# A mixer's tile loop in a hybrid encoder step: the next tile's score products, masks and first inverse level placed between the output averages, and dt loaded with the first group

## The edit

1. `dt_in` moves from the second load group to the first (5 and 7 DMAs become 6 and 6). PE and DVE wait for the first group alone ahead of the front's `sums`; the second is waited for at `h_att` (PE) and at the front's step `yc` (DVE, which reads the gate).
2. SP issues the first group of tile i+2 when PE's `y_rwkv` and DVE's last `wkv` of tile i are done, ahead of the wait for DVE's `y_rwkv`.
3. The next tile's `mt`, `n_off`, `q2`, `nt` (PE), `mt_pt`, `t_off`, `t0`, `qi2`, `nt_qt` (DVE) and `u_off`, `u0`, `lev2` to `lev32` (POOL, `lev2` now first) become steps of the front: they stand between the averages of the tile before. Score banks change from 6, 0, 1 to 5, 4, 0; the averages use banks 7 and 2.
4. The body then begins with `tu2`; `keys`, `bonus`, `h_att`, `h_keys` and the front's sums are placed between the levels, each one level later than before. On DVE, `front_seg` comes behind `qi16` and with `front_scores`.
5. The front's `yc_inter` comes behind `rhs1`, and `yc_intra`, `yc_sum`, `yc` behind `sa1`; they stood together ahead of `rhs1`. `yd_ln`, `yd_rms` come ahead of `yb_square`.

No arithmetic is added or taken away, and the number of matmuls is the same.

The diff, cut to its core (the lists of names in `STEPS` follow the code and are left out):

```diff
-        IN_LOADS, LOADS = 5, 7
+        IN_LOADS, LOADS = 6, 6
...
             def tile(i, j, more):
                 at_tile(i)
-                sync.wait_ge(*v_s.at("y_rwkv"))
-                settle()
                 if more:
                     sync.wait_ge(*pe_s.at("y_rwkv"))
+                    sync.wait_ge(*v_s.at(f"wkv{NCH - 1}"))
                     settle()
                     load_in(i + 2, j)
+                sync.wait_ge(*v_s.at("y_rwkv"))
                 sync.wait_ge(*v_f.before())
...
                     sync.wait_ge(stored, i * 16 + 16)
-                    settle()
-                    sync.wait_ge(*pe_s.at("h_keys"))
                     settle()
                     load(i + 2, j)
...
+            def head_first():
+
+                pool.wait_ge(*v_f.at("mt_pt"))
+                level(2)
+                for r in rows:
+                    mul(g_f, uinv[r], mt_pt[r, :, :, 0:L], bc(bc(c["up1"][r, :], 1, PAIRS), 1, NCH), f"u_off{r.start}")
+                for r in rows:
+                    mul(g_f, uinv[r], uinv[r], bc(bc(c["eye"][r, :], 1, PAIRS), 1, NCH), f"u0{r.start}", ALU.add)
+
+            def head_levels():
+                for n in c["levels"][2:]:
+                    level(n)
...
                 pool.wait_ge(*a_s.at("yd_copy"))
                 mul(g_s, yd[:, :, :], yd[:, :, :], bc(gains[:, 1, :], 2, TT), "yd_gain")
+                if more:
+                    head_first()
                 pool.wait_ge(*a_s.at("yb_square"))
                 mul(g_s, yb[:, :, :], yb[:, :, :], bc(kvec[:, 3, :], 2, TT), "yb_gain")
                 if more:
-                    front_square()
+                    head_levels()
...
+            def head_scores(j):
+
+                pe.wait_ge(*v_f.at("ssd_state"))
+                settle()
+                scores(5, bneg[j], j).then_inc(*pe_f.did("mt"))
+                by_head(4, lambda hh, q, k: chunk(kr[j][halves[hh], q, 0, :], k), chan(bneg[j]), L).then_inc(*pe_f.did("n_off"))
+
+            def head_level():
+
+                pe.wait_ge(*g_f.at(f"lev2_{rows[-1].start}"))
+                pe.wait_ge(*v_f.at("t0"))
+                settle()
+                for k in range(NCH):
+                    of_chunk(6, 0, lev[2], tinv, k).then_inc(*pe_f.did(f"q2_{k}"))
+
+            def head_nt(j):
+
+                pe.wait_ge(*a_f.at("yc_ln"))
+                settle()
+                scores(0, khat[j], j).then_inc(*pe_f.did("nt"))
...
+                pe.wait_ge(*g_f.at(f"u0{rows[-1].start}", 1))
+                pe.wait_ge(*v_f.at("nt_qt", 1))
+                pe.wait_ge(*a_s.before())
+                settle()
+                tu_level(2)
+
+                by_head(3, chan(rv[j]), eye, HEAD)
+                by_head(4, chan(bneg[j]), eye, HEAD)
+                by_head(5, chan(khat[j]), eye, HEAD).then_inc(*pe_s.did("keys"))
+                q_level(4)
+                mm(ps[:, 0, 0:4 * TT], c["headones"][:, :], flat(rk[j])).then_inc(*pe_s.did("bonus"))
+                tu_level(4)
...
-                q_level(4)
-                tu_level(4)
+                tu_level(8)
                 if more:
-                    ready(pe, jn, nn)
                     in_ready(pe, jn, nn)
                     front_sums(jn, True)
-                q_level(8)
+                q_level(16)
                 if more:
                     front_head_sums(jn, True)
-                tu_level(8)
-                q_level(16)
+                tu_level(16)
                 if more:
                     front_cb(jn)
-                tu_level(16)
...
+                if more:
+                    head_scores(jn)
                 pe.wait_ge(*a_s.at("yd_copy"))
-                pe.wait_ge(*v_s.at(f"wkv{NCH - 1}"))
                 settle()
-                mm(ps[:, 1, 0:4 * TT], c["headmean"][:, :], flat(yd2))
+                mm(ps[:, 7, 0:4 * TT], c["headmean"][:, :], flat(yd2)).then_inc(*pe_s.did("yd_ms"))
                 pe.wait_ge(*a_s.at("yb_copy"))
                 settle()
-                mm(ps[:, 6, 0:4 * TT], c["headmean"][:, :], flat(yb)).then_inc(*pe_s.did("yb_mean"))
+                mm(ps[:, 2, 0:4 * TT], c["headmean"][:, :], flat(yb)).then_inc(*pe_s.did("yb_mean"))
+                if more:
+                    pe.wait_ge(*a_s.at("yd_ln"))
+                    head_level()
                 pe.wait_ge(*a_s.at("yb_square"))
                 settle()
                 mm(ps[:, 2, 0:4 * TT], c["headmean"][:, :], flat(yb2)).then_inc(*pe_s.did("yb_var"))
+                if more:
+                    head_nt(jn)
...
+                        if more and k == NCH - 1:
+                            if stage == "rhs":
+                                front_inter()
+                            else:
+                                front_yc(jn, nn)
...
-                    if more and k == 0:
-                        front_yc(jn)
                 if more:
                     front_ssd_state()
+                    head_inverse()
 
                 vec.wait_ge(*pe_s.at("yb_mean"))
-                btt(yb[:, :, :], yb[:, :, :], four(6), SUBTRACT, "yb_centred")
-
-                vec.wait_ge(*a_s.at("yd_rms"))
+                btt(yb[:, :, :], yb[:, :, :], four(2), SUBTRACT, "yb_centred")
+                if more:
+                    head_level()
+                    head_nt()
+
+                vec.wait_ge(*a_s.at("yb_rstd"))
```

More of the change, by code:

```diff
@@ L1230 @@
         'pe': [
-            'mt', 'n_off', 'nt', 'keys', 'bonus', 'q2_0', 'h_att', 'tu2_0', 'h_keys', 'q4_0', 'tu4_0', 'q8_0',
-            'tu8_0', 'q16_0', 'tu16_0', 'h_kv', 'rhs0', 'sa0', 'kv0', 'h_out', 'y_rwkv', 'yb_mean', 'yb_var',
+            'tu2_0', 'keys', 'q4_0', 'bonus', 'tu4_0', 'h_att', 'q8_0', 'h_keys', 'tu8_0', 'q16_0', 'tu16_0',
+            'h_kv', 'rhs0', 'sa0', 'kv0', 'h_out', 'y_rwkv', 'yd_ms', 'yb_mean', 'yb_var',
         ],
         'vector': [
[2 rows of a table removed]
+            'qi4_0_0', 'qi4_0_64', 'b_key0', 'b_key64', 'bonus_v', 'qi8_0_0', 'qi8_0_64', 'att_own0', 'att',
@@ L1560, in ready @@
             eng.wait_ge(loaded[j], n * 16 * LOADS + 16 * LOADS)
-        def fronts_done(eng, me):
-            for s in front_steps:
-                if s is not me:
-                    eng.wait_ge(*s.before())
         @block.sync
@@ L1747, in body @@
             def body(j, n, more):
-                fronts_done(act, a_f)
-                act.wait_ge(*pe_s.at("keys"))
-                for r in rows:
-                    b(v_tok[r].rearrange("p c q v -> p (c q v)"), ps[r, 3, 0:NCH * 256], ACT.Copy, f"v_tok{r.start}")
-                    b(k_key[r].rearrange("p c q v -> p (c q v)"), ps[r, 5, 0:NCH * 256], ACT.Copy, f"k_key{r.start}")
                 def level(m):
@@ L1762, in body @@
                 level(2)
+                act.wait_ge(*pe_s.at("keys"))
+                for r in rows:
+                    b(v_tok[r].rearrange("p c q v -> p (c q v)"), ps[r, 3, 0:NCH * 256], ACT.Copy, f"v_tok{r.start}")
+                    b(k_key[r].rearrange("p c q v -> p (c q v)"), ps[r, 5, 0:NCH * 256], ACT.Copy, f"k_key{r.start}")
+                level(4)
                 act.wait_ge(*pe_s.at("h_keys"))
@@ L1949, in body @@
-                by_head(5, chan(khat[j]), eye, HEAD).then_inc(*pe_s.did("keys"))
-                pe.wait_ge(*v_s.at(f"t_off{rows[-1].start}"))
-                settle()
-                mm(ps[:, 0, 0:4 * TT], c["headones"][:, :], flat(rk[j])).then_inc(*pe_s.did("bonus"))
-                def of_chunk(bank, at, left, right, k):
-                    for h in range(HEADS):
-                        hh, q = h % 2, h // 2
-                        last = mm(ps[hrows[hh], bank + k, at + q * L:at + (q + 1) * L],
-                                  left[hrows[hh], k, q, :], right[hrows[hh], k, q, :])
-                    return last
@@ L2253, in bank_mats, with qi_level @@
                     return ps[r, bank, 0:NCH * 4 * width].rearrange("p (m t) -> p m t", t=width)
[L2255 to L2265 removed]
+                def qi_level(m):
+                    for k in range(NCH):
+                        vec.wait_ge(*pe_s.at(f"q{m}_{k}"))
+                        for r in rows:
+                            qi_of(btt, m, k, r, f"qi{m}_{k}_{r.start}")
+                qi_level(4)
                 vec.wait_ge(*pe_s.at("keys"))
```

200 lines of the change are left out of this document (100 added, 100 removed), and 15 rows, old and new, of the table STEPS.

## The program it belongs to

```python
# RWKV-7: a recurrence over tokens, then a norm per head (width 64), then the bonus
S = S * w_t + sa * (kk_t * a_t) + v_t * k_t          # sa = S @ -kk_t ; y_t = S @ r_t
m = mean(y); var = mean((y - m) ** 2)                # over the head
y = (y - m) * rsqrt(var + eps) * ln_g + ln_b + bonus
# Mamba-2 SSD: chunk scores from cumsum(dt * A), y = scores @ x + inter-chunk part, rms_norm over 512 channels
# HGRN2: chunked attention and state, rms_norm per head
```

## Baseline

| | us |
|---|---|
| median of 3 runs (lowest, highest) | 3781.03 (3768.44, 3786.89) |
| the profiled execution, its own time | 3779.5 |
| its span in the trace | 3777.7 |
| PE busy in the span | 3241.9 (86%) |
| DVE, ACT, POOL busy | 1600.5, 913.2, 314.0 |

### One profiled run, no edit

One profiled execution on the slowest core, in us unless ns is written; L12 is line 12 of the kernel. 1 busy time (PEld: TensorE's weight loads), 2 busy tenths in 40 slices (PEclk: granted clock), 3 DMA queues, 4 the chain that ended last, 5 costly groups with the idle time before them and its releaser, 6 DMA issues. The chain is left out here.

```text
span 3777.7 us, 72832 instructions
## 1 busy us (share of the span) xinstructions
PE 3241.9 (86%) x30816; PEld 2811.6 (74%) x30816; DVE 1600.5 (42%) x2516; ACT 913.2 (24%) x1767; POOL 314.0 (8%) x402
## 2 busy tenths in 40 slices
PE   3899999999999988867787777777757699969998
PEld 2799999999999975556676766666644388858887
DVE  5476555565244422334344434434421332234443
ACT  2276544432122210012221221222210211121111
POOL 4000000000000000121211211211220000000000
PEclk9999999999999989978888888989976899989999
DMA  4011222222552253332322322232233143341221
GB/s 104 16 45 43 95 91 88 92 88 71 64 93 91 93 207 139 136 88 67 93 54 54 84 76 54 74 86 54 62 104 125 42 133 115 113 170 51 67 67 56
DMA packets 401267, 325.21 MB, mean 86 GB/s; under 512 B 92560, under 2 KB 367249, under 8 KB 399985
## 3 DMA queue, kind: packets, MB, share of 16 engines
q1 hardware_dynamic: 374272, 304.16, 27.4%
q0 software_dynamic: 4608, 16.78, 1.1%
q10 hardware_dynamic: 22128, 0.35, 0.3%
HBM read 192.77 MB, written 128.48 MB: 85 GB/s over the span
## 5 line engine op out<-in xcount | busy, mean ns | idle before, releaser
L1114 PE MATMUL in_ps<-in_hT_high,in_w_high 128*128 128x420 f32 x2080 | 751.3, 361 | 9.1 <-DVEq L802 9.1
L1114 PE MATMUL in_ps<-in_hT_high,in_w_low 128*128 128x420 f32 x2080 | 735.6, 354 | 0.0
L1114 PE MATMUL in_ps<-in_hT_low,in_w_high 128*128 128x420 f32 x2080 | 735.1, 353 | 0.0
L1114 PEld LDWEIGHTS in_ps<-in_hT_high,in_w_high 128*128 128x128 f32 x2080 | 392.0, 188 | 33.4 <-issue 27.6
L1114 PEld LDWEIGHTS in_ps<-in_hT_low,in_w_high 128*128 128x128 f32 x2080 | 391.6, 188 | 12.7 <-issue 6.3
L1114 PEld LDWEIGHTS in_ps<-in_hT_high,in_w_low 128*128 128x128 f32 x2080 | 391.8, 188 | 6.7
L2136 DVE TENSOR_TENSOR mixp_qi<-mixp_ps,mixp_eye 128x256 f32<-128x256 f32 x160 | 67.9, 425 | 288.0 <-PE mixp_ps L1808 286.6
L1708 ACT ACTIVATE mixp_tu_inv<-mixp_ps 128x512 f32<-128x512 f32 (+1 forms) x160 | 88.7, 554 | 377.6 <-PE mixp_ps L1808 376.2
L2947 PE MATMUL mixo_ps<-mixo_w_high,mixo_y_high 128*128 128x512 f32 x512 | 158.7, 392 | 18.3 <-DVE mixo_w_low L2923 18.3
L1808 PE MATMUL mixp_ps<-mixp_triu,mixp_dt_in 128*64 128x128 f32 (+1 forms) x512 | 74.8, 349 | 104.3 <-DMA mixp_dt_in<-dts 104.3
L2947 PE MATMUL mixo_ps<-mixo_w_high,mixo_y_low 128*128 128x512 f32 x512 | 158.7, 391 | 0.0
(11 more groups left out here) (592 smaller groups left out, 6022.2 us busy)
## 6 DMA issues: line engine op xcount, KB each, us to landing
pc<-in_outs SPq DMA_DIRECT2D x270, 208.0 KB, 2.0
in_w_tile<-in_w_in_dram SPq DMA_DIRECT2D x52, 512.0 KB, 4.1
mixp_rw_in<-pc SPq DMA_DIRECT2D x16, 1024.0 KB, 6.4
mixo_y_in<-yt SPq DMA_DIRECT2D x16, 1024.0 KB, 6.1
mixp_gate_io<-pc SPq DMA_DIRECT2D x48, 256.0 KB, 3.3
mixp_hg_in<-pc SPq DMA_DIRECT2D x16, 768.0 KB, 6.8
yt<-mixp_gate_io SPq DMA_DIRECT2D x16, 768.0 KB, 5.4
pc<-in_full SPq DMA_DIRECT2D x8, 1040.0 KB, 6.1
```

Source lines behind the costliest of these rows:

```text
L1114: last = pe.matmul(o, left(a, k), right(b, k), start=p is passes[0], stop=p is passes[-1])
```

## On the chip

Change in run time: -4.2%.

| | before | after |
|---|---|---|
| median of 4 runs each (lowest, highest), us | 3778.26 (3768.44, 3786.89) | 3619.52 (3616.35, 3624.33) |
| span of the profiled execution | 3777.7 | 3614.6 |

The ratio is 0.9582 (95% interval 0.9554 to 0.9609): the changed kernel is 4.2% faster. The forecast was 3592, in a range of 3540 to 3660: right in sign, mechanism and range, with 24 us too much of a gain in the span.

A forecast was written before the change was run, and what follows sets the result against it. PE's idle time, first its wait for dt_in, was taken to bound the mixer. A tile: 38.8 + 17.3 + 1 = 57.1, plus 2.7 for the turn, 59.8 instead of 72.86; 183 and 4 less gave 3592, range 3540 to 3660.

The forecast's parts named there:

- The wait for dt: PE's wait for dt_in ahead of the front's sums, 5.2 us a tile, goes, with 1.7 for the clock.
- The wait has to go before anything else counts: The dt_in wait counts from the tile's end, so whatever else is saved early in a tile is given back there.
- Head on PE, tail, levels: PE from y_rwkv on: tu2 from 11.1 us, sums asked for at 26.7, tu32 ends at 38.8 instead of 50.0.
- Rival (a): The tail becomes a chain over four engines, head not hidden: 9.0 us a tile saved, 3653; chance 0.17.
- rhs and the clock behind it: Tile's second half: PE's 3.05 us idle for rhs becomes some 0.6, 2.45 gained, and 2.5 for the clock.
- The loop's turn: Every second tile, between nt and tu2: the turn's idle time and lower clock stay, 5.4 us, 2.7 a tile.
- Last tile: Tile 15, whose head now lies in tile 14's tail, gains up to 5.1 us, taken as 4.
- POOL against DVE's output steps: lev8 to lev32 beside DVE's six output steps: cost 0 to 2.8 us a tile, taken as 0, hidden by bonus.
- (b): Rival: PE is filled, 54 us a tile, 18.9 less, 3515; needs a loop turn costing nothing; chance 0.12.
- (c): Rival: slower, the clock falls with a fuller PE, 33 us more a tile, 4240; chance 0.03.
- (d): Rival: the DMA wait isn't gone, as the first group lands after 26.7 us; 3676; chance 0.05.

The follow-up runs named there:

- the run without the loads: Changed kernel with parts 1 and 2 undone (dt last in the second group, SP waiting for DVE's y_rwkv first): 3766.9 us, ratio 0.9983.
- laid out, with the group late: Changed kernel, tiles 0 to 13 without a loop on PE, DVE, ACT, POOL, second load group behind PE's tu8: 3558.0 us; with lev8 to lev32 behind y_ssd 3535.9.
- rounds of four: Changed kernel with 4 tiles in a round of the hardware loop instead of 2: 3606.9 us, ratio 0.9566.
- the last kernel: Changed kernel without the tile loop, second load group late, nt in banks 3 and 4, POOL's lev8 to lev32 behind DVE's y_ssd: 3520.9 us, ratio 0.9315.

## Looking back

### Why the prediction was right, and where its sizes were off

- **The wait for dt.** Right: it goes in every middle tile; the first group landed 10.7 us behind `y_rwkv` (forecast 12), and PE asked at 26.3 (forecast 26.7). But the term is not 5.2 plus 1.7 a tile: alone it gives 53 us and not 97. 30 us of the wait had covered time in which PE's instructions came in, and the clock gave back 13 and not 24. "The wait has to go before anything else counts" is what the run without the loads shows: 8 us left of 159.
- **Head on PE, tail, levels.** Right to half a microsecond up to `tu32` in the tile without a turn, from zero at 2078.20: `tu2` from 11.1 (11.1), the sums at 26.3 (26.7), `tu32` ends at 38.5 (38.8). The next `y_rwkv` ends at 57.9 (57.1). PE's wait ahead of `tu2` is 1.76 (1.4), at `tu32` 1.41 (1.3). Rival (a) did not come: DVE kept up.
- **rhs and the clock behind it.** The wait fell from 2.2 to 0.6 a tile, as forecast on the mean. The clock's share is 1.5 a tile instead of 2.5; 54 us in all instead of 69.
- **The loop's turn, the term that was mis-sized.** "This stays": 5.4 a turn, taken over from the kernel before. In the changed kernel six tiles behind a turn take 65.7 on the mean and six without 58.1, a difference of 7.6 (8.8 in the two tiles shown above). Of the 7.6, 2.4 are longer busy time at the lower clock, where the forecast had 2.6, and 5.2 are idle time, where it had 2.85. What is over is the new gap in `h_keys`, 2.6 on the mean, which the sum put at nothing. Six turns by 65.7 - 62.5 are 19 of the 30 us that the 14 tiles are above the forecast (61.91 against 59.8); 6 come from the six straight tiles, 1.0 each over 57.1, and 4 from the loop's first tile and the laid-out fourteenth. With the second group moved, the turn costs 62.9 - 57.7 = 5.2, the 5.4 of the forecast: the step that failed is that the turn would stay what it was while the loads moved beside it. A wait that I removed had been the fetch's cover, and I named no cover for it. One tile of the kernel before shows the cover at work: a gap of 2.35 marked "issue" ends at 2251.68, right ahead of the wait for dt, and the wait is 2.26 there and 3.8 to 4.6 in the other five behind a turn.
- **Last tile.** PE's last work of the mixer ends 6.9 us earlier behind the 14 tiles (66.7 before, 59.8 now), instead of 4.
- **POOL against DVE's output steps.** Bounds 0 and 2.8, value 0. DVE ended at 17.15; the forecast had 17.9 with the steps one by one and 15.1 apart. Here the Trainium skill's rule (SBUF — State Buffer, SBUF: two separate sides) is borne out: the steps with two SBUF inputs took 1.33 to 1.75 us beside POOL and 0.68 without it. That it costs nothing held for PE's semaphores, since `bonus` did hide it, but not for the time: laid out, with the group late, it cost 22 us, by way of the store as read above. Whether it costs as much in the changed kernel's loop was not run.
- **Rivals (b), (c), (d).** The granted clock rose to 0.96, against (c); the first group came in time, against (d). (b) at 3515 needed a turn that costs nothing: with edits that the forecast did not have, laid out and with DVE's steps and the load groups in order, the kernel took 3520.9.

Open: what decides whether a late packet stops PE. In the loop of two a packet is late beside the second group in tiles with and without a turn, but PE stops in `h_keys` behind a turn alone; laid out and in rounds of four it stops at other places, in some tiles and not in others.

### What to carry to other kernels

When a wait for data goes, look at what else was done under its cover: here instruction loading had used it, and the "issue" line of the waits rose by 30 us as the DMA line fell by 73. Price an edit on loads together with the edits that shorten the work ahead of it, since the same two lines were worth 53 us alone and 147 with the rest. Keep bulk transfers away from a loop's turn, and put POOL's work beside DVE steps that read PSUM and not beside those with two SBUF inputs.

### What the runs showed of the hardware

- PE's "issue" gaps grow beside bulk transfers. With the first group at the turn the gap is 5.34, without 2.67; with the second group in `h_keys` there is one of 2.62, without none. The packet of the instruction queue that ends such a gap starts 2.3 to 2.5 us behind the gap's begin at the turn instead of at most 0.6, and 2.0 to 4.1 later in `h_keys`. The Trainium skill (Runtime: NRT & Kernel Launch, Instruction fetch mechanics) says that instructions are brought in 16 KiB blocks by a DMA queue, that a block's cost is mostly hidden, and that a taken branch breaks the sequential prefetch. The block's size (16.4 KB a packet) and the price of the turn agree with it; "mostly hidden" does not hold here beside a load of 2 MB, and laid-out code without a branch has such gaps too.
- A gap costs twice: behind the turn, with gaps of 3.11, 1.35 and 2.62 us, the mean grant was 0.80 over 23 us, so that PE was at the lower of its two levels (1.2 GHz) for a part of them, and the matmuls took 4.1 us longer (2.4 on the mean of the six turns).
- POOL slowed DVE only where DVE had two SBUF inputs. In the last kernel `lev8` to `lev32` run beside DVE's steps out of PSUM, which keep the times that they have in the changed kernel with POOL idle (0.89 for two, 0.68 and 0.69 from 2157.54 on):

```profile
2048.30 3.97 POOL L1653 TENSOR_TENSOR mixp_lev<-mixp_mt_pt,mixp_up 128x512 f32<-128x512 f32 x3 [4.73 <-DVE mixp_gate_io L2162]
```
```profile
2048.44 0.89 DVE L2162 TENSOR_TENSOR mixp_qi<-mixp_ps,mixp_eye 128x256 f32<-128x256 f32 x2 [0.29 <-PE mixp_ps L1818]
2049.25 0.68 DVE L2171 COPY mixp_b_key<-mixp_ps 128x512 f32<-128x512 f32 x1
2049.96 0.69 DVE L2162 TENSOR_TENSOR mixp_bv<-mixp_ps,mixp_rw_in 128x512 f32<-128x512 f32 x1
```
